# A decoder trunk step on eight cores: the second MLP matrix is prepared one step ahead instead of two, and part of two convolutions moves to TensorE

## The chip, the cores and the metric

One Trainium2 chip, all 8 cores, one launch. The metric is the device time in microseconds of the slowest core. Engines are called PE (TensorE), ACT (ScalarE), DVE (VectorE), POOL (GpSimd) and SP (SyncE, which issues the weight transfers). All data is fp32.

## What is computed

One layer of a hybrid decoder for a prompt of 1024 rows and 8 sample rows. Each core takes 128 prompt rows (with 30 rows before them for the convolutions) and one sample row.

```
mod = silu(c) @ w_ada + b_ada                     # 6 parts: sh1 sc1 g1 sh2 sc2 g2
h = rmsnorm(x) * (1 + sc1) + sh1
u, gb, gc, v, ga, gg = split(h @ w_in)
ya = pooled u;  yb = gb * dwconv3([state, gc*v])
yc = silu(layernorm(dwconv31([state, ga*sigmoid(gg)]) + conf_b))
x = x + g1 * ([ya, yb, yc] @ w_out)
h = rmsnorm(x) * (1 + sc2) + sh2
x = x + g2 * (relu(h @ w_ff1)**2 @ w_ff2)         # 1024 -> 4096 -> 1024
y = rmsnorm(x)
```

## The kernel before

**The weight stream.** Every core reads all weights, some 73 MB, through one buffer `raw` of 11 slots of 1 MB. SP walks a fixed list of 71 groups (two 128x1024 units each, mostly) and issues a transfer (L420) when the slot's former units are used up (L386 to L396). The order is: modulation weights of the first norm, input projection, g1, output projection, sh2, sc2, then the MLP. In the MLP a group holds `ff2` of step f+1 and `ff1` of step f+3, and four more groups hold the g2 modulation weights (after steps 3, 7, 11 and 15).

**The first half.** PE makes 17 input tiles, hidden channels on partitions. Per conv channel block c (three of them), DVE multiplies the gate in (`glu`, L699) and then runs the 31 taps of the wide convolution one by one as scalar_tensor_tensor into `dc` (`tap`, L724 to L735): 93 instructions, woven with the readers of other tiles. The three taps of the short convolution run on POOL (L479 to L492) on all three blocks at once: three products, two sums, then the product with `gb`. PE meanwhile does the pooling product, three units of g1 modulation, and then waits for `conv_done` (L1009) to sum `dc` over channels. Layernorm, output projection, residual, second norm and the sh2 and sc2 modulations follow.

**The MLP.** 32 steps of 128 hidden channels. For step f, PE runs `ff2` of step f (into two accumulating banks) and then `ff1` of step f+3 (`EARLY_FF` is 3). A native fp32 `ff2` product is one matmul instruction that the hardware runs in two passes (L1077). Most steps are split: ACT casts the weights to the rounded type `whi` (L610, `w2_high`), DVE subtracts to get the rest `wlo` (L823, `w2_low`), hidden values are split likewise (`hid_high` L604 on ACT, `hid_low` L817 on DVE), and PE runs three cheap products per half (L1080, L1082, L1084). Steps 0 to 28 are split, 29, 30 and 31 native (`NATIVE_FF2 = 3`). For the sample row DVE accumulates `acc_s` (L833, `sample_part`).

Each engine's order is written out by hand. In the MLP loop ACT does, for each f: `w2_high(f + 2)`, then `hid_relu`, `hid_square`, `hid_high` of step f+3. DVE does: `hid_low(f + 3)`, `w2_low(f + 2)`, `sample_part(f + 2)`. `whi` and `wlo` have three slots each.

Of the kernel before, what the change touches and what calls it, by code (L numbers as in the profile page):

```python
# [7 lines left out]
F32 = mybir.dt.float32  # L8
# [51 lines left out]
NATIVE_FF2 = 3  # L60
# [8 lines left out]

FIRST_TAPS, SECOND_TAPS = 9, 6  # L70
# [76 lines left out]
TILES = ([("in", n) for n in range(len(IN_TILES))] + [("out", d) for d in range(KD)]  # L147
# [49 lines left out]
def build_program():  # L197
# [22 lines left out]
    with es:  # L220
        raw = sb("raw", [P, PAIR_SLOTS, 2 * D])

        whi = sb("whi", [P, W2_SLOTS, D], F32R)
# [28 lines left out]
        sconv = sb("sconv", [P, CONV_C, SCONV_OUT])  # L252
        gp_tap = sb("gp_tap", [P, CONV_C, SCONV_OUT])
# [57 lines left out]
        pool_ps = banks[:, POOL_BANK, 0:POOL_C * POOL_OUT].rearrange("p (c n) -> p c n", c=POOL_C)  # L311
        FGB_BANK = 2
# [22 lines left out]
        conv_done = sem("conv_done")  # L335
# [6 lines left out]
        y_sconv_ready = sem("y_sconv_ready")  # L342
# [86 lines left out]
        def _(gp):  # L429
# [58 lines left out]
            gp.wait_ge(act_read, READ_COUNT[("in", len(IN_TILES) - 1)])  # L488
            ks = slice(POOL_C, POOL_C + CONV_C)
            nc.gpsimd.tensor_mul(y[:, ks, 0:TOK], gb_z[:, :, 0:TOK], sconv[:, :, 0:TOK])  # L490
            nc.gpsimd.tensor_mul(y[:, ks, TOK:OUT_N], gb_z[:, :, TOK:OUT_N], sconv[:, :, SCONV_OUT - 1:SCONV_OUT]
                                 ).then_inc(y_sconv_ready, 1)  # L492
# [17 lines left out]
        def _(act):  # L510
# [19 lines left out]
            square_root(1, COLS, D)  # L530
            for b in range(KD):
                copy_rows(b)
                if b == 2:
# [78 lines left out]
            for f in range(EARLY_FF):  # L612
# [39 lines left out]
        def _(v):  # L652
# [54 lines left out]
            def gated(c):  # L707
# [7 lines left out]
                                     ).then_inc(vec_read, 1)  # L715

# [36 lines left out]
            for i, c in enumerate(last_taps()):  # L753
# [139 lines left out]
        def _(pe):  # L893
# [76 lines left out]

            pe.wait_ge(cleared, 2)
# [23 lines left out]
            for n in range(1, len(IN_TILES)):  # L995
                if n == FGB_BANK:
                    pe.wait_ge(final_copied, 1)
                in_products(n, range(KD))

# [217 lines left out]
```

## Time and profile before

| | |
|---|---|
| median of 2 runs | 249.28 us (248.08 to 250.48) |
| the profiled execution | 249.18 us, span of its slowest core (core 7) 247.6 us |
| spans of the eight cores | 244.9 to 247.6 us |
| busy, share of the span (core 7) | PE 87%, PE weight load 74%, DVE 57%, ACT 34%, POOL 10% |
| bytes moved by DMA | 74.52 MB, mean 301 GB/s |

A busy share is an average over stages; a stage's own limit is read from who waits for whom in it. The difference between an execution's time and its span, 1.6 us here, lies outside the engines' instructions.

### The profile page before, as it was taken

Reading aid. Unit: us, or ns where it says so; the run is one execution under the profiler, and the core shown is the slowest. Engines: PE = TensorE matmul, PEld = TensorE weight load, DVE = VectorE, ACT = ScalarE, POOL = GpSimd, SP = SyncE. Lnnn points to the kernel's source line nnn. Section 1 sums busy time; section 2 is a strip of 40 time slices with the busy share of each in tenths; the row PEclk is TensorE's granted clock in tenths of the full one; section 3 lists DMA queues with packets and bytes.
Section 4 is the critical chain, followed back from the end, with each engine's and each line's share of the span. In section 5 each row is a group of like instructions: output and inputs, shape, how many; then the busy total and the mean of one; then the engine's idle time right before and its main releaser. Section 6 shows DMA issues by size and latency. Waiting matters only on the chain.

```text
span 247.6 us, 5137 instructions; the slowest of 8 cores (244.9 to 247.6 us)
## 1 busy us (share of the span) xinstructions
PE 214.6 (87%) x1698; PEld 183.5 (74%) x1698; DVE 142.1 (57%) x291; ACT 84.3 (34%) x188; POOL 23.5 (10%) x48
## 2 busy tenths in 40 slices
PE   6599777999993699987899989999898999979970
PEld 6567657999992489963889867887777999867720
DVE  0043333489999443231378578484784877659453
ACT  1232110321001072230275353563544555454113
POOL 8200000003628300000000000000000000000000
PEclk9779997999999599999799999999999999999997
DMA  6999999999999999999999999999999999993002
GB/s 174 279 342 332 345 332 340 337 351 333 336 355 330 352 300 341 336 319 341 337 345 335 336 335 341 344 335 347 332 322 352 320 343 302 279 348 118 2 0 85
DMA packets 11313, 74.52 MB, mean 301 GB/s; under 512 B 1520, under 2 KB 1528, under 8 KB 2712
## 3 DMA queue, kind: packets, MB, share of 16 engines
q1 hardware_dynamic: 10664, 73.26, 87.7%
q0 software_dynamic: 480, 0.67, 1.5%
q8 instruction: 14, 0.23, 0.5%
q10 hardware_dynamic: 144, 0.26, 0.3%
q14 instruction: 11, 0.09, 0.2%
HBM read 73.53 MB, written 0.66 MB: 300 GB/s over the span
## 4 chain that ended last, share of the span: by engine, by line
DMA 51%; PE 24%; DVE 11%; issue 9%; SPq 2%; ACT 1%; DVEq 0%; ACTq 0%
DMA raw<-w_stream 51%; PE banks L956 13%; DVE dc L733 7%; PE banks L928 5%; SPq L420 2%; PE banks L1077 1%; PE banks L943 1%; PE banks L1034 1%; PE banks L1080 1%; DVE xn L860 1%; PE banks L1084 1%; PE banks L1082 1%; DVE wlo L823 0%; PE banks L937 0%; DVE gl_ext L703 0%
## 5 line engine op out<-in xcount | busy, mean ns | idle before, releaser
L956 PEld LDWEIGHTS banks<-hf,raw 128*128 128x128 f32 x784 | 97.5, 196 | 6.8 <-issue 4.7
L956 PE MATMUL banks<-hf,raw 128*128 128x129 f32 (+3 forms) x784 | 98.9, 284 | 2.5 <-DVE hf L810 1.7
L610 ACT CAST whi<-raw 128x1024 fp32r<-128x1024 f32 x29 | 30.4, 1047 | 35.2 <-DMA raw<-w_stream 35.2
L833 DVE SCALAR_TENSOR_TENSOR acc_s<-raw,hidf,acc_s 128x1024 f32<-128x1024 f32 x30 | 38.4, 1279 | 0.6 <-ACT hidf L598 0.5
L823 DVE TENSOR_TENSOR wlo<-raw,whi 128x1024 fp32r<-128x1024 f32 x29 | 35.4, 1219 | 0.8 <-ACT whi L610 0.7
L733 DVE SCALAR_TENSOR_TENSOR dc<-gl_ext,pack,dc 128x128 f32<-128x128 f32 x90 | 31.6, 418 | 0.8
L1080 PE MATMUL banks<-whi,hid 128*128 128x512 f32 x58 | 25.1, 433 | 6.4 <-DVE wlo L823 6.3
L817 DVE TENSOR_TENSOR hid<-hidf,hid 128x128 fp32r<-128x128 f32 x29 | 8.4, 291 | 33.2 <-ACT hid L604 33.1
L1084 PE MATMUL banks<-whi,hid 128*128 128x512 f32 x58 | 22.9, 395 | 0.0
L1082 PE MATMUL banks<-wlo,hid 128*128 128x512 f32 x58 | 22.9, 394 | 0.0
L1080 PEld LDWEIGHTS banks<-whi,hid 128*128 128x128 f32 x58 | 10.9, 188 | 9.8 <-issue 7.8
L928 PE MATMUL banks<-raw,cact 128*32 128x256 f32 x256 | 16.9, 398 | 0.9 <-DMA raw<-w_stream 0.9
L896 PEld LDWEIGHTS banks<-ones 128*128 128x128 f32 x80 | 11.1, 218 | 5.3 <-issue 5.3
L956 PEld LDWEIGHTS banks<-y,raw 128*128 128x128 f32 x128 | 14.4, 191 | 0.4 <-issue 0.4
L956 PE MATMUL banks<-y,raw 128*128 128x129 f32 x128 | 14.7, 275 | 0.0
L590 ACT ACTIVATE relu<-banks 128x129 f32<-128x129 f32 x32 | 8.8, 276 | 16.8 <-PE banks L956 16.6
L896 PE MATMUL banks<-ones 128*128 128x128 f32 x80 | 12.6, 312 | 2.2 <-POOL cact L433 2.2
L928 PEld LDWEIGHTS banks<-raw,cact 128*32 128x32 f32 x256 | 8.3, 112 | 7.3 <-issue 3.8
L1084 PEld LDWEIGHTS banks<-whi,hid 128*128 128x128 f32 x58 | 10.9, 188 | 2.5
L528 ACT COPY ada_rows<-banks 128x256 f32<-128x256 f32 x11 | 4.1, 370 | 24.8 <-PE banks L906 17.8
L598 ACT ACTIVATE hidf<-relu 128x129 f32<-128x129 f32 x32 | 10.0, 312 | 6.3 <-ACT relu L590 5.7
L1082 PEld LDWEIGHTS banks<-wlo,hid 128*128 128x128 f32 x58 | 11.0, 189 | 1.3
(143 smaller groups left out, 156.2 us busy)
## 6 DMA issues: line engine op xcount, KB each, us to landing
raw<-w_stream SPq DMA_DIRECT2D x67, 1024.0 KB, 29.2
raw<-w_stream SPq DMA_DIRECT2D x2, 512.0 KB, 24.1
x<-x_in SPq DMA_DIRECT2D x1, 636.0 KB, 6.5
raw<-w_stream SPq DMA_DIRECT2D x2, 256.0 KB, 25.7
g2b<-g_dram POOLq DMA_DIRECT2D x1, 512.0 KB, 11.8
pack<-pack_in SPq DMA_DIRECT2D x1, 499.0 KB, 3.9
y_out<-sq ACTq DMA_DIRECT2D x1, 256.0 KB, 2.7
y_out<-sq SPq DMA_DIRECT2D x1, 256.0 KB
```

The lines of the kernel that those rows point to most:

```text
L590: nc.scalar.activation(relu[:, f % 2, :], banks[:, bank_of(("ff1", f)), 0:OUT_N], ACT.Relu).then_inc(act_read, 1)
L598: nc.scalar.activation(hidf[:, f % HID_SLOTS, :], relu[:, f % 2, :], ACT.Square).then_inc(hid_f_ready, 1)
L610: nc.scalar.copy(whi[:, f % W2_SLOTS, :], slot(("ff2", f, 0))).then_inc(hi_ready, 1)
L733: last_tap[c] = step(nc.vector.scalar_tensor_tensor(dc[:, c, 0:TOK], src, conf_w[:, c, t:t + 1], dc[:, c, 0:TOK], ALU.mult, ALU.add))
L823: nc.vector.tensor_sub(wlo[:, s, :], slot(("ff2", f, 0)), whi[:, s, :].bitcast(F32)).then_inc(lo_ready, 1)
L833: nc.vector.scalar_tensor_tensor(acc_s[:], slot(unit), weight, acc_s[:], ALU.mult, ALU.add).then_inc(w2_read, 1)
L896: nc.tensor.matmul(banks[:, BUSY_BANK, 0:P], ones[:], ones[:], start=True, stop=True, skip_group_check=True)
L928: last = nc.tensor.matmul(banks[j * C_ROWS:(j + 1) * C_ROWS, ADA_BANK, 0:QCOLS], cact[:, k, :], slot(unit)[:, j * QCOLS:(j + 1) * QCOLS], ...
L956: last = nc.tensor.matmul(banks[:, bank_of(tile), 0:src.shape[-1]], slot(unit)[:, k * P:(k + 1) * P], src, start=(k == 0), stop=(k == KD - ...
L1080: nc.tensor.matmul(out, hid[:, s, 0, :], whi[:, w, cs], start=(f == 0), stop=False, skip_group_check=True)
L1082: nc.tensor.matmul(out, hid[:, s, 0, :], wlo[:, w, cs], start=False, stop=False, skip_group_check=True)
L1084: last = nc.tensor.matmul(out, hid[:, s, 1, :], whi[:, w, cs], start=False, stop=False, skip_group_check=True)
```

## The change

Three edits. The MLP prepares `ff2` weights one step ahead: ACT does `w2_high(f + 1)` ahead of the hidden work of step f+3, and DVE does `w2_low(f + 1)` and `sample_part(f + 1)` ahead of `hid_low(f + 3)`. Step 29 becomes split too (`NATIVE_FF2 = 2`). Taps 27 to 30 of the wide convolution and all 3 taps of the short one become products on PE with diagonal matrices: 21 diagonals (ACT scales the identity, three per turn of the first modulation loop), 12 wide products after input tile 13, 9 short ones after the last input tile; DVE adds the wide ones to `dc` and multiplies the short ones with `gb`. POOL's short convolution goes. ACT loads the sigmoid table right after the first square root.

```diff
-NATIVE_FF2 = 3
+NATIVE_FF2 = 2
+PE_TAP0 = 27
+CONV_DIAGS = (CK - PE_TAP0) * CONV_C
+DIAGS = CONV_DIAGS + SK * CONV_C
+DIAGS_PER_TURN = 3
+CONV_AFTER = 13
 ...
-    left = [CK - FIRST_TAPS - SECOND_TAPS, CK - SECOND_TAPS, CK]
+    left = [PE_TAP0 - FIRST_TAPS - SECOND_TAPS, PE_TAP0 - SECOND_TAPS, PE_TAP0]
 ...
 # POOL
-            gp.wait_ge(vec_read, READ_COUNT[("in", IN_TILES.index(("gc", CONV_C - 1)))])
-            mask_halo(cv_ext, SK - 1)
-            for t in range(SK):
-                weight = sconv_w[:, :, t:t + 1].broadcast_to([P, CONV_C, SCONV_OUT])
-                done = step(nc.gpsimd.tensor_mul(gp_tap[:] if t else sconv[:], cv_ext[:, :, t:t + SCONV_OUT], weight))
-                gp.wait_ge(gp_step, done)
-                if t:
-                    done = step(nc.gpsimd.tensor_add(sconv[:], sconv[:], gp_tap[:]))
-                    gp.wait_ge(gp_step, done)
-            ... (and the two products with gb_z)
             gp.wait_ge(masked, CONV_C)
+            gp.wait_ge(short_masked, CONV_C)
 ...
 # ACT, first modulation loop
             square_root(1, COLS, D)
+            act.wait_ge(root_ready, 1)
+            nc.scalar.activation(preload[:], eps[:], ACT.Sigmoid)
             for b in range(KD):
                 copy_rows(b)
+                for i in range(b * DIAGS_PER_TURN, min((b + 1) * DIAGS_PER_TURN, DIAGS)):
+                    ... (scale = the tap's weight column)
+                    nc.scalar.activation(diag[:, i, :], ident, ACT.Identity, scale=scale).then_inc(diag_ready, 1)
 ...
 # ACT, MLP
-                if f < 2:
-                    w2_high(f)
+                if f == 0:
+                    w2_high(0)
             for f in range(FF_C):
-                if f + 2 < SPLIT_FF2:
-                    w2_high(f + 2)
+                if f + 1 < SPLIT_FF2:
+                    w2_high(f + 1)
                 if f + EARLY_FF < FF_C:
                     hid_relu(f + EARLY_FF)
 ...
 # DVE
+            v.wait_ge(tile_full, TILE_AT[("conv", len(IN_TILES))] + 1)
             v.wait_ge(v_step, steps[0])
-            nc.vector.nop().then_inc(conv_done, 1)
+            nc.vector.tensor_add(dc[:, :, 0:TOK], conv_ps, dc[:, :, 0:TOK]).then_inc(vec_read, 1)
+            ... (two products of sconv_ps with gb_z into y)
 ...
-            w2_low(1)
             hid_low(2)
-            sample_part(1)
             for f in range(FF_C):
+                if f + 1 < SPLIT_FF2:
+                    w2_low(f + 1)
+                if f + 1 < LAST:
+                    sample_part(f + 1)
                 if f + EARLY_FF < SPLIT_FF2:
                     hid_low(f + EARLY_FF)
-                if f + 2 < SPLIT_FF2:
-                    w2_low(f + 2)
-                if f + 2 < LAST:
-                    sample_part(f + 2)
 ...
 # PE
+            def wide_taps():
+                wait_read(pe, tile_before(("conv", len(IN_TILES))))
+                pe.wait_ge(diag_ready, CONV_DIAGS)
+                pe.wait_ge(states_placed, 1)
+                pe.wait_ge(masked, CONV_C)
+                for i in range(CONV_DIAGS):
+                    t, c = PE_TAP0 + i // CONV_C, i % CONV_C
+                    last = nc.tensor.matmul(conv_ps[:, c, :], diag[:, i, :], gl_ext[:, c, t:t + TOK], start=(i == 0),
+                                            stop=(i >= CONV_DIAGS - CONV_C), skip_group_check=True)
+                last.then_inc(tile_full, 1)
 ...
                 in_products(n, range(KD))
+                if n == CONV_AFTER:
+                    wide_taps()
+            ... (the 9 short products likewise, behind short_masked)
-            pe.wait_ge(conv_done, 1)
+            wait_read(pe, ("conv", len(IN_TILES)))
             column_sums(dc, OUT_N)
```

The list of groups, their slots and the bytes are the same.

## Rows read from the trace of the kernel before

**Rows 1.** The cores: span and mean granted clock of core 4 and core 7.
```profile
core 4: 246.4 us, clock 0.934
...
core 7: 247.6 us, clock 0.952
```

**Rows 2.** The page, part 2: tenths of the 16 DMA engines busy, 40 slices.
```profile
DMA  6999999999999999999999999999999999993002
```

**Rows 3.** Windows, core 7: length, busy of PE, PEld, DVE, ACT, POOL; clock; DMA share; GB/s.
```profile
80.00:85.00 5.00, 2.32 (x14) 1.76 (x18) 3.00 (x12) 0.00 (x0) 2.64 (x9) 0.55 0.99 344
...
125.00:221.00 96.00, 89.25 (x624) 76.86 (x624) 66.90 (x79) 48.13 (x103) 1.15 (x2) 1.00 1.00 333
```

**Rows 4.** The page, part 4: the chain that ended last, by engine.
```profile
DMA 51%; PE 24%; DVE 11%; issue 9%; SPq 2%; ACT 1%; DVEq 0%; ACTq 0%
```

**Rows 5.** Timeline of DVE: start, length, line, shape, count; two stretches of taps.
```profile
69.17 2.70 DVE L733 SCALAR_TENSOR_TENSOR dc<-gl_ext,pack,dc 128x128 f32<-128x128 f32 x10
...
72.06 10.37 DVE L733 SCALAR_TENSOR_TENSOR dc<-gl_ext,pack,dc 128x128 f32<-128x128 f32 x24
```

**Rows 6.** Timeline of POOL: the first product of the short convolution.
```profile
73.17 0.98 POOL L483 TENSOR_TENSOR sconv<-cv_ext,pack 128x393 f32<-128x393 f32 x1
```

**Rows 7.** Timeline of PE: the channel sums of dc, and the wait before them.
```profile
82.68 1.63 PE L943 MATMUL banks<-dc,ones 128*128 128x129 f32 x6 [5.34 <-DVEq L761]
```

**Rows 8.** The waits: modulation products waiting for weights; total, times, longest.
```profile
PE banks L928 <- DMA raw<-w_stream: 0.9, 3, 0.5
```

**Rows 9.** Timeline of an MLP step whose weights had landed (steps 22 to 24).
```profile
205.97 1.95 PE L956 MATMUL banks<-hf,raw 128*128 128x129 f32 x16
...
207.81 0.47 PE L1080 MATMUL banks<-whi,hid 128*128 128x512 f32 x1
...
208.07 0.28 ACT L590 ACTIVATE relu<-banks 128x129 f32<-128x129 f32 x1 [0.51 <-PE banks L956]
...
209.01 0.30 ACT L604 CAST hid<-hidf 128x128 fp32r<-128x128 f32 x1
...
209.28 1.95 PE L956 MATMUL banks<-hf,raw 128*128 128x129 f32 x16
...
209.62 1.22 DVE L823 TENSOR_TENSOR wlo<-raw,whi 128x1024 fp32r<-128x1024 f32 x1
...
210.99 0.48 PE L1080 MATMUL banks<-whi,hid 128*128 128x512 f32 x1
```

**Rows 10.** Timeline of the MLP's start: both casts and the subtraction.
```profile
122.72 0.30 ACT L604 CAST hid<-hidf 128x128 fp32r<-128x128 f32 x1
122.92 1.04 ACT L610 CAST whi<-raw 128x1024 fp32r<-128x1024 f32 x1
...
124.06 1.23 DVE L823 TENSOR_TENSOR wlo<-raw,whi 128x1024 fp32r<-128x1024 f32 x1 [0.65 <-ACT whi L610]
```

**Rows 11.** Timeline of PE: the two g2 units behind step 7.
```profile
152.97 1.07 PE L928 MATMUL banks<-raw,cact 128*32 128x256 f32 x16 [0.54 <-DMA raw<-w_stream]
```

**Rows 12.** Timeline of a step that waited for its weights (step 25).
```profile
215.78 1.04 ACT L610 CAST whi<-raw 128x1024 fp32r<-128x1024 f32 x1 [3.07 <-DMA raw<-w_stream]
...
219.63 0.47 PE L1080 MATMUL banks<-whi,hid 128*128 128x512 f32 x1 [1.72 <-DVE wlo L823]
```

**Rows 13.** Timeline of PE, core 7: step 1; native steps 29 and 30; step 31.
```profile
128.73 0.48 PE L1080 MATMUL banks<-whi,hid 128*128 128x512 f32 x1
...
233.24 3.60 PE L1077 MATMUL banks<-raw,hidf 128*128 128x512 f32 x8
...
236.68 1.02 PE L1102 MATMUL banks<-raw,hidf 128*128 128x512 f32 x2
```

**Rows 14.** Timeline of PE, core 4: step 1, and step 31.
```profile
130.44 0.48 PE L1080 MATMUL banks<-whi,hid 128*128 128x512 f32 x1
...
234.92 1.22 PE L1102 MATMUL banks<-raw,hidf 128*128 128x512 f32 x2
```

**Rows 15.** Windows, core 4: the last stretch.
```profile
221.00:240.00 19.00, 18.00 (x92) 12.28 (x90) 10.85 (x13) 4.35 (x12) 0.00 (x0) 0.81 0.24 82
```

More of the change, by code:

```diff
@@ L144 @@
 MOD_AT = {u: i for i, u in enumerate(MOD_UNITS)}
-TILES = ([("in", n) for n in range(len(IN_TILES))] + [("out", d) for d in range(KD)]
+TILES = ([("in", n) for n in range(CONV_AFTER + 1)] + [("conv", len(IN_TILES))]
+         + [("in", n) for n in range(CONV_AFTER + 1, len(IN_TILES))] + [("sconv", len(IN_TILES) + 1)] + [("out", d) for d in range(KD)]
          + [("ff1", f) for f in range(FF_C)])
@@ L221, in build_program @@
         raw = sb("raw", [P, PAIR_SLOTS, 2 * D])
+        with ExitStack() as early:
+            diag = early.enter_context(nc.sbuf_tensor("diag", [P, DIAGS, P], F32))
         whi = sb("whi", [P, W2_SLOTS, D], F32R)
@@ L311, in build_program @@
         pool_ps = banks[:, POOL_BANK, 0:POOL_C * POOL_OUT].rearrange("p (c n) -> p c n", c=POOL_C)
+        conv_ps = banks[:, bank_of(("conv", len(IN_TILES))), 0:CONV_C * TOK].rearrange("p (c n) -> p c n", c=CONV_C)
+        sconv_ps = banks[:, bank_of(("sconv", len(IN_TILES) + 1)), 0:CONV_C * SCONV_OUT].rearrange(
+            "p (c n) -> p c n", c=CONV_C)
         FGB_BANK = 2
@@ L334, in build_program @@
         masked = sem("masked")
-        conv_done = sem("conv_done")
+        diag_ready = sem("diag_ready")
+        short_masked = sem("short_masked")
         h_ready = sem("h_ready")
@@ L530, in _ @@
             square_root(1, COLS, D)
+            act.wait_ge(root_ready, 1)
+            nc.scalar.activation(preload[:], eps[:], ACT.Sigmoid)
             for b in range(KD):
                 copy_rows(b)
+                for i in range(b * DIAGS_PER_TURN, min((b + 1) * DIAGS_PER_TURN, DIAGS)):
+                    if i < CONV_DIAGS:
+                        t, c = PE_TAP0 + i // CONV_C, i % CONV_C
+                        scale = conf_w[:, c, t:t + 1]
+                    else:
+                        t, c = (i - CONV_DIAGS) // CONV_C, i % CONV_C
+                        scale = sconv_w[:, c, t:t + 1]
+                    nc.scalar.activation(diag[:, i, :], ident, ACT.Identity, scale=scale).then_inc(diag_ready, 1)
                 if b == 2:
@@ L715, in gated @@
                                      ).then_inc(vec_read, 1)
+                wait_read(v, tile)
+                nc.vector.tensor_scalar_mul(cv_ext[:, c, 0:SK - 1], cv_ext[:, c, 0:SK - 1], packed("mask")
+                                            ).then_inc(short_masked, 1)
             def mask_halo(c):
@@ L759, in _ @@
                     step(nc.vector.tensor_add(dc[:, :, TOK:OUT_N], dots[:].unsqueeze(2), conf_b.unsqueeze(2)))
+            v.wait_ge(tile_full, TILE_AT[("conv", len(IN_TILES))] + 1)
             v.wait_ge(v_step, steps[0])
-            nc.vector.nop().then_inc(conv_done, 1)
+            nc.vector.tensor_add(dc[:, :, 0:TOK], conv_ps, dc[:, :, 0:TOK]).then_inc(vec_read, 1)
+            v.wait_ge(tile_full, TILE_AT[("sconv", len(IN_TILES) + 1)] + 1)
+            wait_read(v, ("in", len(IN_TILES) - 1))
+            ks = slice(POOL_C, POOL_C + CONV_C)
+            nc.vector.tensor_mul(y[:, ks, 0:TOK], sconv_ps[:, :, 0:TOK], gb_z[:, :, 0:TOK])
+            nc.vector.tensor_mul(y[:, ks, TOK:OUT_N], sconv_ps[:, :, SCONV_OUT - 1:SCONV_OUT], gb_z[:, :, TOK:OUT_N]
+                                 ).then_inc(vec_read, 1)
             v.wait_ge(side_full, 3)
@@ L998, in _ @@
                 in_products(n, range(KD))
+                if n == CONV_AFTER:
+                    wide_taps()
+            sconv = ("sconv", len(IN_TILES) + 1)
+            wait_read(pe, tile_before(sconv))
+            pe.wait_ge(diag_ready, DIAGS)
+            pe.wait_ge(short_masked, CONV_C)
+            for t in range(SK):
+                for c in range(CONV_C):
+                    last = nc.tensor.matmul(sconv_ps[:, c, :], diag[:, CONV_DIAGS + t * CONV_C + c, :],
+                                            cv_ext[:, c, t:t + SCONV_OUT], start=(t == 0 and c == 0),
+                                            stop=(t == SK - 1), skip_group_check=True)
+            last.then_inc(tile_full, 1)
             wait_read(pe, ("in", IN_TILES.index(("gb", CONV_C - 1))))
```

11 lines of the change are left out of this document (2 added, 9 removed).

## The prediction

> **What bounds the kernel now.** I read the cores first: spans differ by 2.7 us, core 7 sets the time, core 4 is 1.2 us behind it [rows 1]. Then the slices: the DMA engines are nine tenths busy or more from the second slice to the thirty-sixth [rows 2], so the weight stream runs without a gap until slice 36 ends, 36 x 6.19 = 223 us. The chain of waits says the same: over half of it is weight transfers [rows 4]. The reader is to see that an earlier start of any middle stage brings no byte sooner: with the engines at a share of 1.00 [rows 3] free slots are not what the stream lacks, and the change leaves list, slots and bytes as they are. But the windows show a second limit beside the first: from 125 to 221 us PE is busy 93% of the time while DMA is at 1.00 [rows 3]. In the MLP the two run nearly at one speed, so what counts is how long an MLP step takes when its weights have landed.
>
> That I read from one such step. PE starts ff2 of step 22 at 207.81, ff1 of step 25 at 209.28 and ff2 of step 23 at 210.99 [rows 9]: 1.47 for an ff2, 1.71 for an ff1, 3.18 us a step. Behind PE runs a loop: the ff1 that starts at 205.97 gives relu at 208.07, hid_high at 209.01, then hid_low and wlo at 209.62, then ff2 at 210.99 [rows 9]. That is 5.02 us, plus 1.47 for the ff2 ahead of the ff1, so 6.49 us. It spans two steps, because hid_low of step f+4 stands ahead of w2_low of step f+3 on DVE: 3.25 us a step, only just above PE's own 3.18.
>
> **The MLP order.** Now the loop after the change, from ACT's list: w2_high(f+2) stands behind hid_high(f+3), which needs ff1(f+3), which PE runs behind ff2(f); and ff2(f+2) needs that cast. Terms: ff2(f) to ff1(f+3) 1.47; ff1 to relu 2.10; relu to hid_high 0.94 [rows 9]; hid_high to cast 0.20; cast to wlo 1.14 [rows 10]; wlo to ff2 1.37 [rows 9]. Sum 7.22 us over two steps, 3.61 us a step, against 3.25 before. Before, the cast was off this loop: it ran beside a step of PE work. The wait is not new, but the cast and the subtraction now follow the hidden work one after the other, and on DVE the rest has room: the subtraction is 1.22 [rows 9], the sample part as wide, hid_low an eighth of it, some 2.7 us in 3.61.
>
> There is a gain too. When weights are late, step 25 shows cast at 215.78 and ff2 at 219.63, 3.85 us [rows 12], since the subtraction queues behind relu, square, cast and hid_low of another step. After the change it is 1.14 + 1.37 = 2.51, if ACT is free when the weights land: 1.3 us less for a starved step. It counts only if the loop has not made the kernel late by then.
>
> The end by the loop, core 7: the chain through the odd steps goes from step 1 to step 29 in 14 turns, 14 x 7.22 = 101.1, and all four pairs of g2 units (behind steps 3, 7, 11, 15) stand in it with 1.07 each [rows 11], 4.3. From 128.73 [rows 13] that puts ff2(29) at 234.1. It is split now, 1.47; ff2(30) stays native at (236.68 - 233.24)/2 = 1.72 [rows 13]. Step 31 then starts at 237.3 instead of 236.68: +0.6 us. Making step 29 split is in this sum: 0.25 us less on PE; its cast, subtraction and hidden split lie on ACT and DVE beside ff1(31) and ff2(28); with that cover gone it would cost up to 1.14 + 1.37.
>
> Core 4 has more to lose. Step 1 starts at 130.44 and step 31 at 234.92 [rows 14], and in the last stretch its granted clock is 0.81 [rows 15]. The middle stages (below) can bring step 1 forward by 0 to 3 us; I take 3.0, since the bounding work there is PE and DVE: 127.4 + 105.4 = 232.8. From 221 on, the PE part of a turn, 1.47 + 2.10, is 1/0.81 longer, 0.8 us a turn, 1.6 turns: 1.3 us. The last two ff2 take (1.47 + 1.72)/0.81 = 3.9. Step 31 at 238.0, +3.1 us, and 246.4 becomes 249.5 us. So core 4 sets the time, not core 7 (247.6 + 0.6 = 248.2).
>
> **The convolutions.** DVE loses 12 taps, and POOL's work beside the rest goes. Ten taps take 2.70 us with POOL idle, the last 24 take 10.37 [rows 5] while POOL works [rows 6]. After: 12 x 0.27 = 3.2 from 72.1, so 75.3, and one addition. DVE's addition, its two short-convolution products and three small masks are new; the nearest rows bound each between a tap's 0.27 and the 1.22 of a 1024-wide subtraction [rows 9], and nearer the tap, as none is wider than 387: 2 to 3 us in all, with room until PE is ready. PE gains 12 + 9 products of two passes; an ff1 of 16 passes is 1.71 us, so 42 passes are 4.5 us. They replace PE's idle 5.34 us before the sums [rows 7]: PE was ready at 77.3, is ready at 81.8, and starts them 0.9 us earlier than 82.68. The idle time also halved the clock: 0.55 granted from 80 to 85 [rows 3], the lower level of 1.2 GHz for most of it, which I expect gone, worth 1 to 2 us more. Together 1 to 3 us earlier into the output projection.
>
> At the MLP's start little of it is left on core 7: the modulation products already wait for weights there (0.9 us in three waits [rows 8]), so 0 to 0.4 us. The work that waits instead leaves PE idle before ff1(0), and a lower clock there can cost some 1.5 us (an ff1 at half speed); bounds for step 1 are therefore -0.4 to +1.5 us on core 7 and -3 to +1.5 on core 4.
>
> The traces show POOL's share in the slow taps: 0.43 us each against 0.27. The Trainium skill, page SBUF — State Buffer, section "SBUF: two separate sides", says that a VectorE instruction with two SBUF inputs and a GpSimd one that reads SBUF exclude each other for the whole instruction, and the loser waits. By it the state copies that POOL now starts at 72 us would delay the last taps by up to their own length; by the rows PE is not ready before 81.8, so either way the sums start the same.
>
> **ACT early on.** A table load, 21 diagonals (0.30 each, as a 128x128 cast [rows 9], 6.3 us in eight turns) and one wait go into the first modulation loop, which follows the landing of one group of 1 MB in 3 us at 344 GB/s [rows 3]; in each turn 0.9 us stands in 3; the later gate activation loses its table load, but `glu` waits for the ga tile on PE anyway. Nothing, either way; without that cover the last turn's 0.9 us, which run behind its row copy, would at worst delay the first gate. No queue of SP or POOL is moved past anything that frees a slot sooner: sample_part keeps its place right behind w2_low.
>
> **The sum.** Slowest span 249.5, and 249.18 - 247.6 = 1.6 around it: 251.1; rounded down for the landings that I do not know, 251.0 us. The profiled execution, 249.18, lies 0.1 below the median of 249.28. It is +0.7%, inside what a measurement can tell from no change (2%).
>
> **The rivals.** (a) The forecast, the longer loop shows partly: 249.9 to 252.5, chance 0.60. (b) The stream hides all: starved steps win back 1.3 us each as often as the loop loses 0.36 a step. Then core 7 sets the time at 247.2 to 248.2 of span, 248.8 to 249.8 us. For it: step 25 waited 3.07 us for its weights [rows 12], more than eight steps of the loop's excess; against: six more steps follow it, and PE's 93% [rows 3] leaves 7 us in 96 where 30 steps lose 0.36 each, 11 us. Chance 0.21. (c) Slower: core 4's step 1 isn't earlier, because PE idles and its clock falls just before the MLP. Its price is the 3.0 that I took off: span 252.5, time 254.1; a delay of 1 us beyond is over 2%. It decides if step 1 on the slowest die is later than 130.4. Chance 0.11. (d) Faster: the loop does not bind, as ACT gets to the cast sooner than I read; then the last starved step (25) hands its 1.3 us and the 0.25 of step 29 to the end: 247.6, or 246 if the 3 us of the middle survive as well. Against: the stream ends at the same time, and rows 9 leave no gap between hid_high and cast. Chance 0.08.
>
> **Range and chances.** 248.4 to 253.6 takes in (a), most of (b) and the better part of (c). Faster by over 2% (under 244.3) 0.02, slower by over 2% (over 254.3) 0.06, within 0.92.
>
> **What the profile would show.** Steps whose weights have landed at 3.6 us instead of 3.2, alternating short and long gaps, with ff2 waiting for wlo and wlo for the cast; ACT's waits for landings, such as the 3.07 us of step 25, shorter, since it is late itself; PE without the 5.34 us wait, sums near 81.8 and a full clock from 80 to 85; stream share 1.00 to the same 225 us; core 4 the slowest. Wrong if the cast of step f+2 starts before hid_high(f+3) ends, if landings shift, or if the clock falls within the MLP.

## The result and the profile after

The changed kernel takes 252.32 us (median of 11 runs, 249.85 to 259.79) against 248.74 for the kernel before on the same chip (10 runs): a ratio of 1.0123, 95% interval 1.0082 to 1.0164. It is slower by 1.2%, a measured loss, though under the 2% that it takes to tell two single timings of this kernel apart. Its profiled execution took 251.09 us, span 249.5. In two of the eleven runs pairs of cores (2 and 3 with 6 and 7; 4 and 5) had a mean clock of only 0.87 to 0.89: ratios leave such runs out, here and below, while the medians take in every run.

The time stands 1.6 us above the slowest span in the profiled execution, and 1.5 to 2.5 us, on the mean 2.0, over the ten executions that the ratio counts. In the kernel before it was 1.6.

The cores of the changed kernel (span, mean granted clock). Core 2 sets the time; core 4, which should have, is the fastest of the eight.
```profile
core 2: 249.5 us, clock 0.959
...
core 4: 246.6 us, clock 0.962
```

The DMA engines by slices, and the chain that ended last. The stream is as full as in [rows 2], but its share of the chain has gone from 51% [rows 4] to 20%, and PE, DVE and ACT have taken its place.
```profile
DMA  5999999999999999999999999999999999991002
...
PE 39%; DMA 20%; DVE 16%; ACT 11%; issue 9%; SPq 2%; ACTq 1%; DVEq 1%
```

Three of the costliest groups of the changed kernel (shapes and count | busy, mean ns of one | idle just before them, and what ended most of it). The cast `whi` waits 0.1 us in all, where in the kernel before (the first line) it waited 35.2 us for landings. `wlo` waits 18.2 us for the cast and ff2 9.3 us for `wlo`. A wait for the stream has become a wait for the next engine.
```profile
L610 ACT CAST whi<-raw 128x1024 fp32r<-128x1024 f32 x29 | 30.4, 1047 | 35.2 <-DMA raw<-w_stream 35.2
...
L841 DVE TENSOR_TENSOR wlo<-raw,whi 128x1024 fp32r<-128x1024 f32 x30 | 36.8, 1225 | 18.2 <-ACT whi L617 18.2
...
L1120 PE MATMUL banks<-whi,hid 128*128 128x512 f32 x60 | 25.9, 432 | 9.3 <-DVE wlo L841 9.3
...
L617 ACT CAST whi<-raw 128x1024 fp32r<-128x1024 f32 x30 | 31.3, 1043 | 0.1
```

Timeline of core 2 through one turn of the loop, with landed weights, to set beside [rows 9]. Read it as one chain: ff1 at 196.85, relu 198.95, hidden cast 199.88, cast of the weights 200.09, `wlo` 201.24, ff2 202.61. That is 5.76 us, and the 1.46 us from ff2 (199.42) to the next ff1 (200.88) close it at 7.22 us for two steps.
```profile
196.85 1.95 PE L972 MATMUL banks<-hf,raw 128*128 128x129 f32 x16
...
198.95 0.28 ACT L597 ACTIVATE relu<-banks 128x129 f32<-128x129 f32 x1 [1.01 <-PE banks L972]
...
199.42 0.47 PE L1120 MATMUL banks<-whi,hid 128*128 128x512 f32 x1 [0.62 <-DVE wlo L841]
...
199.88 0.30 ACT L611 CAST hid<-hidf 128x128 fp32r<-128x128 f32 x1
...
200.09 1.04 ACT L617 CAST whi<-raw 128x1024 fp32r<-128x1024 f32 x1
...
200.88 1.95 PE L972 MATMUL banks<-hf,raw 128*128 128x129 f32 x16
...
201.24 1.23 DVE L841 TENSOR_TENSOR wlo<-raw,whi 128x1024 fp32r<-128x1024 f32 x1 [0.57 <-ACT whi L617]
...
202.61 0.47 PE L1120 MATMUL banks<-whi,hid 128*128 128x512 f32 x1
```

The same core's ff2 of steps 1 and 29, and the first products of step 31, as in [rows 13]. From step 1 to step 29 it is 105.83 us. Away from the g2 units the steps go in turn 4.04 and 3.19 us apart, and so they do on every core.
```profile
129.50 0.47 PE L1120 MATMUL banks<-whi,hid 128*128 128x512 f32 x1 [0.47 <-DVE wlo L841]
...
235.33 0.47 PE L1120 MATMUL banks<-whi,hid 128*128 128x512 f32 x1 [0.17 <-DVE wlo L841]
...
238.51 1.02 PE L1142 MATMUL banks<-raw,hidf 128*128 128x512 f32 x2
```
On six cores the stretch takes 105.7 to 105.9 us. On core 0 it is 106.21 and on core 6, which starts step 1 early (126.49), 107.98: there the g2 products behind step 3 wait 2.05 us for their weights. So the stream still holds a core that comes too early.
```profile
137.38 1.07 PE L944 MATMUL banks<-raw,cact 128*32 128x256 f32 x16 [2.05 <-DMA raw<-w_stream]
```

Three windows of core 2 (length, busy of PE, PEld, DVE, ACT, POOL, clock, DMA share, GB/s). From 80 to 85 us the clock is 1.00 where it was 0.55 [rows 3]. From 118 to 122 us it is 0.50, the 1.2 GHz level, while PE works at its first three ff1.
```profile
80.00:85.00 5.00, 5.00 (x61) 3.33 (x60) 1.32 (x5) 1.02 (x5) 0.00 (x0) 1.00 1.01 332
...
118.00:122.00 4.00, 4.00 (x21) 4.00 (x20) 0.95 (x4) 0.51 (x2) 0.00 (x0) 0.50 0.99 320
...
125.00:221.00 96.00, 87.87 (x622) 75.84 (x620) 66.62 (x77) 46.47 (x102) 1.15 (x2) 1.00 1.00 333
```

Two windows of core 4 and its ff2 of step 1. The clock is 0.90 where core 2 had 0.50, step 1 starts 3.1 us before core 2's, and in the last stretch the clock is 1.00 and not 0.81 [rows 15].
```profile
118.00:122.00 4.00, 4.00 (x34) 4.00 (x34) 0.88 (x2) 2.35 (x7) 0.00 (x0) 0.90 0.99 334
...
221.00:240.00 19.00, 17.08 (x105) 12.62 (x104) 13.69 (x17) 7.04 (x17) 0.00 (x0) 1.00 0.22 75
```
```profile
126.42 0.47 PE L1120 MATMUL banks<-whi,hid 128*128 128x512 f32 x1
```

The middle of core 2: the diagonal taps, DVE's last twelve taps beside POOL's copies, and the channel sums. The taps on PE wait 0.78 us for `cv_ext`, a wait that I had not seen; the sums start at 83.07, on the other cores at 80.67 to 82.71, and the six take 0.94 us instead of 1.63 [rows 7].
```profile
70.92 2.92 PE L994 MATMUL banks<-gl_ext,diag 128*128 128x128 f32 x24 [0.78 <-DVE cv_ext L721]
...
73.91 3.24 DVE L743 SCALAR_TENSOR_TENSOR dc<-gl_ext,pack,dc 128x128 f32<-128x128 f32 x12
...
75.04 0.39 POOL L495 COPY new<-gl_ext 128x90 f32<-128x90 f32 x1
...
83.07 0.94 PE L959 MATMUL banks<-dc,ones 128*128 128x129 f32 x6
```

### The profile page after: what moved, and what is told of

It is laid out like the page before. It is cut to its first block, busy times and chain, and to the rows that moved or that the text cites. A ratio compares the mean times of both kernels' runs of the same rounds, so it can differ in the third digit from the quotient of the medians.

```text
span 249.5 us, 5237 instructions; the slowest of 8 cores (246.6 to 249.5 us)
## 1 busy us (share of the span) xinstructions
PE 218.0 (87%) x1742; PEld 189.2 (76%) x1742; DVE 139.6 (56%) x287; ACT 90.8 (36%) x212; POOL 16.3 (7%) x40
## 4 chain that ended last, share of the span: by engine, by line
PE 39%; DMA 20%; DVE 16%; ACT 11%; issue 9%; SPq 2%; ACTq 1%; DVEq 1%
PE banks L972 21%; DMA raw<-w_stream 20%; DVE wlo L841 7%; ACT whi L617 6%; DVE dc L743 5%; PE banks L1120 4%; PE banks L944 3%; PE banks L1124 3%; PE banks L1122 3%; SPq L431 2%; ACT hidf L605 2%; ACT relu L597 2%; PE banks L994 1%; PE banks L1035 1%; PE banks L959 1%
## 5 line engine op out<-in xcount | busy, mean ns | idle before, releaser
L972 PEld LDWEIGHTS banks<-hf,raw 128*128 128x128 f32 x784 | 99.7, 199 | 8.4 <-issue 6.3
L972 PE MATMUL banks<-hf,raw 128*128 128x129 f32 (+3 forms) x784 | 101.0, 287 | 4.4 <-DMA raw<-w_stream 2.7
L841 DVE TENSOR_TENSOR wlo<-raw,whi 128x1024 fp32r<-128x1024 f32 x30 | 36.8, 1225 | 18.2 <-ACT whi L617 18.2
L1120 PE MATMUL banks<-whi,hid 128*128 128x512 f32 x60 | 25.9, 432 | 9.3 <-DVE wlo L841 9.3
L617 ACT CAST whi<-raw 128x1024 fp32r<-128x1024 f32 x30 | 31.3, 1043 | 0.1
L743 DVE SCALAR_TENSOR_TENSOR dc<-gl_ext,pack,dc 128x128 f32<-128x128 f32 x78 | 24.1, 374 | 1.1 <-issue 0.2
L1124 PE MATMUL banks<-whi,hid 128*128 128x512 f32 x60 | 23.6, 393 | 0.0
L944 PE MATMUL banks<-raw,cact 128*32 128x256 f32 x256 | 15.9, 382 | 0.5 <-DMA raw<-w_stream 0.5
L912 PEld LDWEIGHTS banks<-ones 128*128 128x128 f32 x80 | 11.9, 232 | 5.0 <-issue 5.0
L912 PE MATMUL banks<-ones 128*128 128x128 f32 x80 | 13.4, 327 | 2.2 <-POOL cact L444 2.2
L611 ACT CAST hid<-hidf 128x128 fp32r<-128x128 f32 x30 | 9.0, 299 | 4.3 <-ACT hidf L605 0.4
```

Of the source, the lines that this page charges most:

```text
L617: nc.scalar.copy(whi[:, f % W2_SLOTS, :], slot(("ff2", f, 0))).then_inc(hi_ready, 1)
L743: last_tap[c] = step(nc.vector.scalar_tensor_tensor(dc[:, c, 0:TOK], src, conf_w[:, c, t:t + 1], dc[:, c, 0:TOK], ALU.mult, ALU.add))
L841: nc.vector.tensor_sub(wlo[:, s, :], slot(("ff2", f, 0)), whi[:, s, :].bitcast(F32)).then_inc(lo_ready, 1)
L912: nc.tensor.matmul(banks[:, BUSY_BANK, 0:P], ones[:], ones[:], start=True, stop=True, skip_group_check=True)
L944: last = nc.tensor.matmul(banks[j * C_ROWS:(j + 1) * C_ROWS, ADA_BANK, 0:QCOLS], cact[:, k, :], slot(unit)[:, j * QCOLS:(j + 1) * QCOLS], ...
L972: last = nc.tensor.matmul(banks[:, bank_of(tile), 0:src.shape[-1]], slot(unit)[:, k * P:(k + 1) * P], src, start=(k == 0), stop=(k == KD - ...
```

## The experiments

Twelve kernels ran in three groups, each group on one chip beside the kernel before: e1 to e4 (before 249.37 us), e5 to e8 on a slower chip (253.25), and e9 to e12 (250.02). I compare ratios, and times within a group only. The theory is the loop of the forecast. Its rivals are the convolutions, the last step being split, and a late start of the MLP after a lower clock.

The time goes by the slowest core. Beside it stands here the typical core: the median span over all cores of the executions that the ratio counts, in us (e8 has only one of them).

| kernel | ratio | typical core | kernel before, same chip |
|---|---|---|---|
| e1 cast two ahead | 1.0053 | 245.3 | 245.3 |
| e2 order alone | 1.0146 | 248.9 | 245.3 |
| e3 convolutions alone | 0.9994 | 244.9 | 245.3 |
| e4 subtraction first | 0.9943 | 243.5 | 245.3 |
| e5 changed, one copy | 1.0067 | 251.3 | 249.3 |
| e6 before, one copy | 0.9995 | 249.3 | 249.3 |
| e7 changed, 32 products | 1.0192 | 254.6 | 249.3 |
| e9 changed again | 1.0068 | 247.8 | 245.5 |
| e11 changed, three copies | none | 255.1 | 245.5 |
| e12 changed, 8 products | 1.0026 | 246.8 | 245.5 |
| e10 before, subtraction first | 0.9900 | 243.9 | 245.5 |

**e1: the cast alone put back.** The changed kernel, with ACT's cast two steps ahead again.
```
-                if f == 0:
-                    w2_high(0)
+                if f < 2:
+                    w2_high(f)
             for f in range(FF_C):
-                if f + 1 < SPLIT_FF2:
-                    w2_high(f + 1)
+                if f + 2 < SPLIT_FF2:
+                    w2_high(f + 2)
```


> The changed kernel with ACT's casts back at two steps ahead; all else (convolutions, split step 29, DVE's order) as changed. Loop theory (the cast behind the hidden work closes a loop of 7.22 us over two steps): the loop is 6.49 us again, steps with landed weights take 3.2 us, ACT waits for landings again, and the time is 248.3 to 249.3 us, that of the kernel before. Rival (the loss comes from the convolution part, through a later start of the MLP and a busier PE, or from the split step 29): about 251.5 us, as changed.

Measured: 250.69 us, ratio 1.0053 (1.0011 to 1.0095). The wait changed back as expected: the casts again wait for landings, 30.0 us in all.
```profile
L617 ACT CAST whi<-raw 128x1024 fp32r<-128x1024 f32 x30 | 31.4, 1046 | 30.4 <-DMA raw<-w_stream 30.0
```
The time came back by only about half, where I had expected all of it, and the interval leaves out 1.00. But the cores are back: the typical one ends at 245.3, as in the kernel before. What is left lies outside their spans. In the executions that count, the time stands 2.2 to 2.8 us above the slowest span, on the mean 2.5, where it is 1.5 to 1.6 in all 29 executions of the kernel before on this chip; that is 0.9 of the 1.25 us by which the mean time is longer. No trace shows what fills it. The other 0.3 us is in the slowest core alone, 247.5 on the mean against 247.2. The profiled execution, which the ratio does not count, has two such slow cores (0 and 1, at 248.5 and 248.1, the others at 243.6 to 245.8). In the last stretch of core 0, PE is busy all through and its clock is 0.81:
```profile
221.00:240.00 19.00, 19.00 (x107) 14.73 (x105) 12.32 (x14) 5.90 (x14) 0.00 (x0) 0.81 0.32 111
```
Such a pair is in the profile of e3 too, whose ratio is 0.9994, so one execution doesn't explain the ratio of e1. The missing half is thus not the loop's: the loop moves the spans, and these came back.

**e2: the MLP order alone, in the kernel before.** The same two edits of ACT the other way round, and DVE's order as in the change; three native steps, convolutions as before.
```
-                if f + 2 < SPLIT_FF2:
-                    w2_high(f + 2)
+                if f + 1 < SPLIT_FF2:
+                    w2_high(f + 1)
 ... (DVE)
+                if f + 1 < SPLIT_FF2:
+                    w2_low(f + 1)
+                if f + 1 < LAST:
+                    sample_part(f + 1)
                 if f + EARLY_FF < SPLIT_FF2:
                     hid_low(f + EARLY_FF)
-                if f + 2 < SPLIT_FF2:
-                    w2_low(f + 2)
-                if f + 2 < LAST:
-                    sample_part(f + 2)
```


> The kernel before with the new MLP order alone on ACT and DVE; convolutions and step 29 as before. Loop theory: steps alternate 4.05 and 3.17 us, 7.22 over two, ACT hardly waits for landings, and the time is 251 to 253 us; above the changed kernel by up to 1 us where the MLP starts later. Rival (convolutions or step 29): 248.3 to 249.3 us.

Measured: 252.95 us, ratio 1.0146 (1.0098 to 1.0193), the whole loss of the change; the typical core is 3.6 us later. Timeline of core 2, first products of three ff2: 4.05 and 3.17 us apart.
```profile
195.63 0.47 PE L1078 MATMUL banks<-whi,hid 128*128 128x512 f32 x1
...
199.68 0.48 PE L1078 MATMUL banks<-whi,hid 128*128 128x512 f32 x1 [0.63 <-DVE wlo L823]
...
202.85 0.48 PE L1078 MATMUL banks<-whi,hid 128*128 128x512 f32 x1
```
Neither the convolutions nor step 29 has a part in this kernel. The order does it.

**e3: the convolutions and the early table alone.** The changed kernel with the whole MLP of before.
```
-NATIVE_FF2 = 2
+NATIVE_FF2 = 3
 ... (w2_high, w2_low, hid_low, sample_part in the order of before)
```


> The kernel before with the new convolutions and the early table alone; MLP order and native steps as before. Stream theory (an earlier middle brings nothing, as the stream ends at the same time): 248.3 to 249.3 us, no difference that can be measured, though the output projection starts 1 to 3 us earlier. Rival that the middle's gain survives: 246 us. Rival that the convolution part is what costs: 251 us.

Measured: 249.21 us, ratio 0.9994 (0.9956 to 1.0033): nothing, either way. The largest part of the diff is worth nothing here, because what the middle gains is waited for again: its casts still wait 34.4 us for landings, where they waited 35.2.

**e4: cast two steps ahead, and the weights ahead of the hidden work on DVE.** e1, and in DVE's list `w2_low(f + 2)` stands before `hid_low(f + 3)`.
```
+            w2_low(1)
             hid_low(2)
+            sample_part(1)
             for f in range(FF_C):
-                if f + 1 < SPLIT_FF2:
-                    w2_low(f + 1)
-                if f + 1 < LAST:
-                    sample_part(f + 1)
+                if f + 2 < SPLIT_FF2:
+                    w2_low(f + 2)
                 if f + EARLY_FF < SPLIT_FF2:
                     hid_low(f + EARLY_FF)
+                if f + 2 < LAST:
+                    sample_part(f + 2)
```


> The changed kernel with casts two ahead on ACT, and on DVE w2_low(f+2) ahead of hid_low(f+3), sample part last. The subtraction then needs only the cast: the loop over two steps is gone, steps with landed weights take PE's own 3.18 us, and a step that waited for its weights needs 1.14 + 1.37 = 2.5 us from cast to ff2 instead of 3.85. Loop theory: the end comes 1.3 to 1.6 us sooner than with e1, 247 us. Rival (the stream's end and PE's own 3.18 us set the end): the same time as e1, 248.8 us.

Measured: 248.47 us, ratio 0.9943 (0.9896 to 0.9989), faster than before. Timeline of core 2, a step that waited for its weights: cast at 213.34, ff2 at 215.86, 2.52 us. In [rows 12] the same stretch takes 3.85 us.
```profile
213.34 1.05 ACT L617 CAST whi<-raw 128x1024 fp32r<-128x1024 f32 x1 [1.88 <-DMA raw<-w_stream]
...
214.49 1.23 DVE L841 TENSOR_TENSOR wlo<-raw,whi 128x1024 fp32r<-128x1024 f32 x1 [1.43 <-ACT whi L617]
...
215.86 0.47 PE L1122 MATMUL banks<-whi,hid 128*128 128x512 f32 x1
```
The forecast gave this 1.3 us to the change and said that the loop might use it up first. It did: in the change no cast has to wait for weights. Here the loop is open, and the gain shows: the typical core ends 1.8 us before that of the kernel before and of e1, a little more than the 1.3 to 1.6 us expected.

**e5 and e6: a small addition to the loop, in the changed kernel and in the one before.** One ACT copy of one element in each step, right behind the hidden cast.
```
                     if f + EARLY_FF < SPLIT_FF2:
                         hid_high(f + EARLY_FF)
+                    nc.scalar.copy(preload[:], eps[:])
```


> The changed kernel with one more ACT instruction a step, a copy of one element per partition (some 0.2 us) between hid_high and the next cast. Loop theory: that passage lies once in each loop of two steps, so 7.22 becomes 7.4, a step 3.7, and the end comes 14 x 0.2 = 2.8 us later: about 255 us, 1.1% over the changed kernel. Rival (ACT has room, 36% busy; the cast's place costs nothing by itself): no change, 252 us.

> The kernel before with the same added ACT instruction at the same place. There the cast is two steps ahead and off the loop. Loop theory: no change, 248.5 to 249.5 us. Rival (any more work on ACT costs): 251 to 252 us.

Measured: e5 254.98 us, ratio 1.0067 (1.0036 to 1.0097); e6 252.56 us, 0.9995 (0.9963 to 1.0028). The kernel before takes no harm, as it should with some 35 us of waits for landings on ACT. e6 came as expected. For the changed kernel the dose was too small to decide, less than half of the 0.2 us a turn that I had expected: its two steps took 7.30 to 7.31 us instead of 7.22, so the copy cost 0.09 us a turn, 1.3 us over 14 turns, and the changed kernel did not run on that chip to compare with. Inconclusive, and the reason for e11.

**e7 and e8: products ahead of the MLP to keep PE's clock up.** Four 128x128 products on ones behind each of the last modulation units; e7 is the changed kernel with them, e8 is e4 with them.
```
             for k in range(KD):
                 mod_unit(SC2, k)
+                keep_busy(4)
```


> The changed kernel with four idle products of 128 columns (into the spare bank) behind each sc2 modulation unit, so that PE doesn't idle while it waits for weights ahead of the MLP. In the changed kernel's trace the granted clock was 0.50 from 118 to 122 us on four cores and 0.76 to 1.00 on the others, and step 1 started at 129.5 against 126.4 us. Clock theory: clock near 1.00 there, step 1 at 126 to 127.5 us on all cores; as the loop has no slack, the end moves with it, 1 to 2 us: 250.5 to 251 us. Rival (the stream takes the gain): 252 us.

> The kernel of e4 (casts two ahead, subtraction ahead of hid_low) with the same idle products as e7. Stream theory: steps wait for weights from about step 9 on, so an earlier start of the MLP is given back: the same time as e4, 247.5 to 248.5 us, step 1 earlier by 1 to 2 us all the same. Rival (the start of the MLP reaches the end here too): 246.5 us.

Measured: e7 263.26 us, the median of six runs of which three took 257 to 260 us and three 267; its ratio, from the first three, is 1.0192 (1.0125 to 1.0259). e8 261.31 us, for which no ratio could be formed. Both expectations missed. The clock was 1.00 from 118 to 122 us on all cores of e7, but the products themselves put the MLP's start off to between 121.6 and 127.0 us, and step 1 started at 130.9 to 137.9. On core 1 it went from 135.5 to 241.4 at step 29, 105.9 us, and so it is on all eight (105.8 to 105.9): a late start is never made good.

In e8 the rows differ from core to core, which makes it the more useful of the two. Its cores 1 and 2:
```profile
core 1: 243.0 us, clock 0.971
core 2: 258.5 us, clock 0.881
```
Core 1 started its MLP at 125.06 us and step 1 at 134.0, 4.4 us later than any core of the change, and still ended at 243.0:
```profile
125.06 5.63 PE L974 MATMUL banks<-hf,raw 128*128 128x129 f32 x48 [1.74 <-DVE hf L828]
```
With the loop open, PE at 3.18 us a step catches up with the stream; cores 0, 4 and 5, also at a mean clock of 0.97 and with step 1 at 133.4 to 135.2, ended at 248.8 to 249.6, the level of the kernel before on this chip. In e7, with the loop closed, no core caught up, and the typical one ended 5.3 us above that level. Cores 2, 3, 6 and 7 had another trouble, shown by core 2's window: PE busy without a gap, clock 0.81 for 50 us and more.
```profile
170.00:220.00 50.00, 50.00 (x313) 44.47 (x312) 33.15 (x40) 23.77 (x52) 1.15 (x2) 0.81 1.00 317
```

**e9: the changed kernel again**, unedited, as the base of its group.


> The changed kernel once more, unchanged, so that the two kernels derived from it have it beside them on the same chip. Both theories: a ratio to the kernel before between 1.008 and 1.016; steps alternate 4.05 and 3.17 us.

Measured: 251.28 us, ratio 1.0068 (1.0042 to 1.0094). The loss is there on a second chip, at 0.7%, just under what I had expected; the typical core is 2.3 us later. Core 0 sets the time (249.4), with a clock of 0.50 from 118 to 122 us and step 1 at 129.32, as core 2 of the first chip.
```profile
118.00:122.00 4.00, 4.00 (x21) 4.00 (x21) 0.56 (x3) 0.82 (x4) 0.00 (x0) 0.50 0.99 330
```
```profile
129.32 0.47 PE L1120 MATMUL banks<-whi,hid 128*128 128x512 f32 x1 [0.49 <-DVE wlo L841]
```

**e11: the loop lengthened by more.** The changed kernel, with three copies of 128x128 on ACT in each step between the hidden cast and the cast of the weights (`ln_sig`, a buffer no longer in use, takes them).
```
                     if f + EARLY_FF < SPLIT_FF2:
                         hid_high(f + EARLY_FF)
+                    for j in range(3):
+                        nc.scalar.copy(ln_sig[:, j, 0:P], ident)
```


> The changed kernel with three more ACT instructions a step (copies of 128x128, some 0.2 us apart from start to start) between hid_high and the next cast. They lie once in each loop of two steps. Loop theory: two steps take 7.2 + 0.6 = 7.8 us, and the end comes 14 x 0.6 = 8 us after that of the changed kernel on the same chip: ratio to before about 1.045. Rival (ACT has room, 36% busy, and the stream sets the pace): the ratio of the changed kernel, about 1.012.

Measured: 261.82 us (4 runs, 258.41 to 265.65), again with no ratio; the profile, at 258.41, stands 6.7 us above that of e9. Timeline of core 3: the cast starts 0.91 us after the hidden cast, where in the change it was 0.21, and PE stands idle for 1.34 us before ff2.
```profile
199.25 0.47 PE L1122 MATMUL banks<-whi,hid 128*128 128x512 f32 x1
...
200.57 0.30 ACT L611 CAST hid<-hidf 128x128 fp32r<-128x128 f32 x1
...
200.88 0.70 ACT L634 COPY ln_sig<-pack 128x128 f32<-128x128 f32 x3
...
201.48 1.04 ACT L617 CAST whi<-raw 128x1024 fp32r<-128x1024 f32 x1
...
202.62 1.23 DVE L843 TENSOR_TENSOR wlo<-raw,whi 128x1024 fp32r<-128x1024 f32 x1 [1.36 <-ACT whi L617]
...
203.99 0.47 PE L1122 MATMUL banks<-whi,hid 128*128 128x512 f32 x1 [1.34 <-DVE wlo L843]
```
The same core's ff2 of steps 1 and 29:
```profile
128.56 0.47 PE L1122 MATMUL banks<-whi,hid 128*128 128x512 f32 x1 [0.47 <-DVE wlo L843]
...
242.70 0.47 PE L1122 MATMUL banks<-whi,hid 128*128 128x512 f32 x1 [0.78 <-DVE wlo L843]
```
From one to the other it is 114.1 us, where 105.8 stood before: 8.3 us more for 14 turns, 0.6 us a turn, as forecast (the turn shown lost 0.7). At the end 6.7 us of it are left in the two profiles, and 7.3 on the typical core, as step 1 happened to start 1.1 us earlier in this profile than in that of e9 (medians of the eight cores). ACT is busy for only 36% of the span in the changed kernel, and yet each 0.1 us that is put into it at this place costs 1.4 us up to step 29. That settles that the loop, and not the stream, sets the pace from step to step.

**e12: fewer products, earlier.** The changed kernel, with two before and six behind the turn of the last modulation part, where PE waits for `hf`.
```
+            keep_busy(2)
             turn_part(SC2)
+            keep_busy(6)
             for k in range(KD):
                 pe.wait_ge(h_ready, KD + k + 1)
```


> The changed kernel with idle products (spare bank) only where PE waits on other engines ahead of the MLP: two before the sc2 transpose and six after it, 1.3 us beside a wait of 1.7 us. Clock theory: granted clock near 1.00 from 118 to 122 us on all cores and step 1 up to 1.9 us earlier on the cores that had 0.50; as the loop has no slack, the end moves by the same: 0.5 to 1.5 us under the changed kernel on the same chip. Rival (they start the MLP later, or the gain is given back to the stream): no gain.

Measured: 250.53 us, ratio 1.0026 (0.9991 to 1.0061), against 251.28 and 1.0068 for e9 on the same chip; the intervals just overlap. The products fit into the wait: on core 6 they end at 117.11 and the three ff1 start at 117.51, run at full clock in 5.6 us, and step 1 starts at 126.77. On all cores it starts between 124.9 and 126.8, where e9 has 124.8 to 129.3.
```profile
115.61 1.50 PE L912 MATMUL banks<-ones 128*128 128x128 f32 x12
...
117.51 5.62 PE L972 MATMUL banks<-hf,raw 128*128 128x129 f32 x48 [0.40 <-DVE hf L828]
...
126.77 0.47 PE L1122 MATMUL banks<-whi,hid 128*128 128x512 f32 x1
```
But the end did not move with step 1. At the median of the eight cores step 1 comes 2.1 us earlier than in e9 (125.75 for 127.89) and step 29 only 0.5 (233.15 for 233.65), since PE now waits 0.7 to 1.5 us on every core for the weights of the g2 products. On core 3:
```profile
PE banks L944 <- DMA raw<-w_stream: 1.5, 1, 1.5
```
So most of the earlier start went back to the stream, as the rival had it. The lower clock ahead of the MLP is worth at most some 1 us of the loss (the typical core is 1.0 us earlier), on intervals that overlap.

**e10: the kernel before, with DVE's order of e4 and nothing else.**
```
             for f in range(FF_C):
-                if f + EARLY_FF < SPLIT_FF2:
-                    hid_low(f + EARLY_FF)
                 if f + 2 < SPLIT_FF2:
                     w2_low(f + 2)
+                if f + EARLY_FF < SPLIT_FF2:
+                    hid_low(f + EARLY_FF)
                 if f + 2 < LAST:
                     sample_part(f + 2)
```


> The kernel before, with only DVE's order in the MLP changed: w2_low(f+2) ahead of hid_low(f+3), sample part last. Loop theory: the loop through hid_low goes, a step that waited for its weights needs 2.5 us from cast to ff2 instead of 3.85, steps with landed weights 3.18. Then the convolution part of the change adds nothing, and the time is that of e4 against its before: ratio 0.990 to 0.997. Rival (the earlier middle of the new convolutions is needed too): 1.00.

Measured: 247.3 us (10 runs, 246.46 to 248.51), ratio 0.990 (0.9867 to 0.9934), the lowest ratio of all. Two swapped calls beat the kernel before by 1.0%, and do no worse than e4 with its convolutions on PE (the intervals overlap, and the chips differ). Its casts wait 32.5 us for landings, so it ends at the stream's pace:
```profile
L610 ACT CAST whi<-raw 128x1024 fp32r<-128x1024 f32 x29 | 30.4, 1048 | 35.2 <-DMA raw<-w_stream 32.5
```

## Why the prediction was right, and where it was not

**The bound.** Right. The list, the slots and the bytes stayed, the stream stayed full, and earlier stages brought nothing: e3 is 0.9994.

**The loop.** Right in place and size. Its terms measured 1.46, 2.10, 0.93, 0.21, 1.15 and 1.37 us against 1.47, 2.10, 0.94, 0.20, 1.14 and 1.37; the turn is 7.22 us; step 1 to step 29 took 105.83 us against 105.4. e2 shows that the order alone costs all that was lost, e11 that work put into the loop is lost in full on every turn, e8 that a kernel with the loop open makes up for a late start. The split step 29 came as priced: its ff2 takes 1.46 us, the native one of step 30 1.72. On core 7, for which this sum was made, ff2 of step 29 starts at 234.39, where the forecast had 234.1.

**The starved step.** Right in size, 2.52 us against the 2.51 of the sum, but in e4 and not in the change, where the loop had made the kernel late before a cast could starve. The rival in which the stream hides all is out. I had written that ACT's waits for landings would be shorter; they are gone (0.1 us of idle time in all ahead of the casts, 0.5 on core 6). What the stream still holds is the g2 products of a core that starts early, 2.05 us on core 6, which I had not thought of.

**The step that failed: core 4 sets the time, by its clock of 0.81 in the last stretch.** I carried this clock over from [rows 15] as if it belonged to core 4. It belongs to an execution: in three others of the kernel before, on one chip, the two last cores are 2 and 3 (248.0 and 247.8 us, clock 0.936 and 0.933), 4 and 5 (248.2 and 248.3, 0.939 and 0.947), and 6 and 7 (248.4 and 248.5, 0.932 and 0.947). In the profile of the change the clock in the last stretch was 1.00 on all eight cores, and core 4 ended first, at 246.6. The 2.0 us that I charged for it up to step 31 (1.3 on PE's part of the turns, 0.7 on the last two ff2) did not come, nor the slow tail behind it. The term that came in its place was the start of step 1, which I had bounded at -0.4 to +1.5 us on core 7 and at -3 to +1.5 on core 4, and taken at -3.0 there. On core 4 it was even better than the bound, 4.0 us earlier (126.42 for 130.44). On core 2 the worst case came: clock 0.50 at 118 to 122 us, step 1 at 129.50 where that core had it at 127.85 before, 1.65 us later and just beyond the bound. With 105.83 us for the loop and 3.18 for the last two ff2 that is 238.51, and a span of 249.5. The forecast had 238.0 on core 4 and the same 249.5. Two errors offset each other, so it is luck that the span agrees, and it says nothing for this step.

**The term around the span.** I took 1.6 us from the one profile. The profiled execution has 1.6 too, and 251.09 in all. Over the ten executions that count, the slowest span is 249.7 on the mean, as forecast, but the time stands 2.0 above it: 251.7. The rest up to the median of 252.32 comes from the two runs that the ratio leaves out.

**The rival in which the clock falls just before the MLP.** Half of it came. The clock does fall there, on four cores to 0.50; e12 puts this at 1 us at most. It is not all new: in the kernel before it was 0.57 to 0.72 from 118 to 122 us on seven cores. But I had priced it on core 4, which was spared (0.90), and for a core 4 that sets the time. Its condition, step 1 later than 130.4, was met on no core (129.59 at the latest). Its price of 254.1 lies outside the range that was said to take in its better part.

**The middle.** The wait of 5.34 us is gone and the clock from 80 to 85 us is full, as forecast. The sums start at 80.67 to 83.07, median 81.9, where they started at 80.19 to 83.39, median 82.1: the level is the 81.8 of the forecast, the gain 0.2 us and not 0.9, since the taps on PE first wait 0.78 us for `cv_ext` (core 2), which I had not counted. In the profile of e3, which has the same middle, the median is 80.7, so the level of one profile is no finer than some 1 us. By e3 it is worth nothing at the end in any case.

**The last taps and POOL's copies.** The row shows twelve taps in 3.24 us, 0.27 each, with POOL's six copies running between 74.1 and 75.7 us beside them; I took 3.2. The rule of the Trainium skill, page SBUF — State Buffer, section "SBUF: two separate sides", by which the two engines would shut each other out, would have made the taps longer by up to the copies' 1.6 us. Nothing of that is seen for these small copies; in [rows 5] the taps were slower, at 0.43 us, beside POOL's products of 393 columns.

**What stays open.** What makes the time stand further above the slowest span. It is 1.5 to 1.6 us in every execution of the kernel before on the three chips of the experiments, and of e2, e6 and e10, which have the old convolutions, and up to 2.6 in the change and e9, 2.8 in e1, 2.6 in e4, 2.3 in e11, 2.2 in e5 and 2.0 in e3, which have the new ones; but in e7, e8 and e12, which have them too, it is 1.5 to 1.7. This holds most of what e1 did not give back, and 0.4 us of the change. No kernel changed the split of step 29 alone; that e4, which has it, gains on the typical core no less than e10, which has not (1.8 and 1.6 us, on different chips), speaks against a cost of it.

## What to carry to other kernels

Before moving a step on one engine, write down the chain that goes through every engine and back to the same instruction a turn or two later, add its terms from the timeline, and compare it with the busiest engine and with the stream: an engine that is idle for most of the span can stand in the chain that sets the time. Preparing data later than needed removes slack even if it removes no time, and then a delay ahead of the loop arrives at its end one to one (e7), while an earlier start can still be lost to the stream (e12). Where a queue is in order, put the work that a late transfer releases ahead of the work that has time; here two swapped calls gave 1.0%, and moving 21 tap products to PE gave nothing.

## What the runs showed of the hardware

**A granted clock of 0.81 comes on pairs of cores, and not on the same ones.** In the profile of the kernel before it is on cores 4 and 5 in the last stretch [rows 15], in that of e1 on 0 and 1, in that of e3 on 0 and 1 (0.83), in that of e8 on 2, 3, 6 and 7 from 125 us. PE of these cores has no gap there: it is busy for 11.00 us of the 11 from 221 to 232, or in e8 for 95 to 96 us of the 96 from 125 to 221. That alone does not bring it: in e10 all eight cores are busy for 11.00 of the same 11 us, at a clock of 1.00. Nor does the longer loop keep it off. In all seven profiles with that loop (the change, e2, e5, e7, e9, e11, e12) the clock from 221 to 240 us is 1.00 on all cores, but two other executions of e2 have a mean clock of 0.80 to 0.83 on cores 4 to 7. What makes one pair fall and not another is not shown. The Trainium skill, page TensorE: Matmul & The Clock Gate, section "Seeing it yourself", has a limiter at 13/16 (0.8125) that takes a whole die. The value agrees with the 0.81 of these rows. The extent agrees in those two executions of e2; in the profiles it was on two cores of a die while the other two had 1.00, and there the measurement decides.

**A few products in a wait hold the clock.** In e12 eight products, 0.71 + 1.50 us of PE time on core 6, kept the clock at 1.00 from 118 to 122 us on all cores, and e12 is 0.4% nearer to the kernel before than e9, on intervals that overlap. In e7, 32 products of 9.3 us in all kept it too, and the kernel lost 1.9%, more than the change it should have mended, as they stood ahead of the MLP and not inside a wait.
